# Plain and seven-product pairs in the up projections of a fused block: a first part all plain, and the sums of two pairs made in the down projection

**Profile.** The page is one execution under the profiler, slowest core; times in us unless marked ns, Lnnn a source line. Parts: engine busy times, 40 slices in busy tenths (PEclk is TensorE's granted clock), DMA queues, the critical chain, the costliest instruction groups (busy, mean ns, idle before and its releaser), DMA issues.

```text
span 2870.3 us, 42000 instructions
## 1 busy us (share of the span) xinstructions
PE 2782.4 (97%) x16287; PEld 2423.6 (84%) x16287; DVE 1728.1 (60%) x2519; ACT 1492.5 (52%) x2387; POOL 1640.6 (57%) x930
## 2 busy tenths in 40 slices
PE   9999999999999999999999999789999999999998
PEld 7877777898998787789898978678989878889897
DVE  6767528485665593848485646746727556376372
ACT  6546536464545683646363544635526446455362
POOL 5435557565657577656565758526646542375554
PEclk9999999999999999999999999999999999999999
DMA  4211222233233222223223333022233322132332
GB/s 148 81 61 58 70 78 97 96 102 103 96 99 98 72 92 92 88 88 104 98 94 103 96 88 110 8 67 95 93 106 107 91 90 74 60 101 85 110 99 86
DMA packets 88934, 257.32 MB, mean 90 GB/s; under 512 B 17441, under 2 KB 22689, under 8 KB 88737
## 3 DMA queue, kind: packets, MB, share of 16 engines
q1 hardware_dynamic: 77600, 252.14, 27.3%
q10 hardware_dynamic: 11136, 2.49, 0.5%
HBM read 248.30 MB, written 2.10 MB: 87 GB/s over the span
## 4 chain that ended last, share of the span: by engine, by line
PE 70%; DVE 16%; ACT 4%; issue 4%; POOL 3%; DMA 1%; DVEq 0%; SPq 0%; ACTq 0%; POOLq 0%
PE bank L452 9%; PE bank L454 9%; PE bank L453 9%; PE bank L1570 8%; PE bank L1571 8%; PE bank L1572 8%; DVE bank L1941 2%; POOL wlo L3537 1%; PE bank L484 1%; PE bank L489 1%; PE bank L485 1%; DVE bank L2002 1%; DVE bank L1999 1%; DVE w_sy L1952 1%; PE bank L1007 1%
## 5 line engine op out<-in xcount | busy, mean ns | idle before, releaser
L3537 POOL TENSOR_TENSOR wlo<-raw,whi 128x1024 fp32r<-128x1024 f32 (+3 forms) x214 | 471.4, 2211 | 527.6 <-ACT whi L397 520.0
L397 ACT ACTIVATE whi<-raw 128x1024 fp32r<-128x1024 f32 (+3 forms) x494 | 459.1, 933 | 480.6 <-DMA raw<-in_f_dn 188.7
L452 PE MATMUL bank<-h_hi,whi 128*128 128x512 f32 x864 | 341.5, 395 | 2.2 <-ACT xbc L1216 2.2
L1840 POOL TENSOR_TENSOR wlo<-raw,whi 128x1024 fp32r<-128x1024 f32 (+1 forms) x112 | 258.5, 2324 | 138.1 <-ACT whi L397 138.1
L454 PE MATMUL bank<-h_hi,wlo 128*128 128x512 f32 x864 | 336.4, 389 | 0.0
L453 PE MATMUL bank<-h_lo,whi 128*128 128x512 f32 x864 | 336.3, 389 | 0.0
L1850 POOL TENSOR_TENSOR wlo<-raw,whi 128x1024 fp32r<-128x1024 f32 x84 | 202.5, 2410 | 146.4 <-DVE w_sy L1952 68.3
L452 PE MATMUL bank<-w_act_hi,whi 128*128 128x512 f32 x648 | 252.8, 390 | 1.7 <-POOL wlo L1840 1.3
L454 PE MATMUL bank<-w_act_hi,wlo 128*128 128x512 f32 x648 | 252.2, 389 | 0.0
L453 PE MATMUL bank<-w_act_lo,whi 128*128 128x512 f32 x648 | 252.1, 389 | 0.0
L1855 POOL TENSOR_TENSOR wlo<-raw,whi 128x512 fp32r<-128x512 f32 x84 | 109.0, 1298 | 192.5 <-DVE bank L1941 192.5
(11 more groups left out here) (589 smaller groups left out, 7965.1 us busy)
## 6 DMA issues: line engine op xcount, KB each, us to landing
raw<-in_f_up SPq DMA_DIRECT2D x216, 512.0 KB, 3.3
raw<-in_f_dn SPq DMA_DIRECT2D x64, 512.0 KB, 3.4
raw<-in_f_dn SPq DMA_DIRECT2D x32, 384.0 KB, 3.0
raw<-in_ssd_xbc SPq DMA_DIRECT2D x22, 512.0 KB, 3.3
raw<-in_lru_in SPq DMA_DIRECT2D x20, 512.0 KB, 3.4
raw<-in_ev_in SPq DMA_DIRECT2D x20, 512.0 KB, 3.6
raw<-in_f_dn SPq DMA_DIRECT2D x32, 320.0 KB, 3.0
raw<-in_ssd_z SPq DMA_DIRECT2D x16, 512.0 KB, 3.4
```

Of the source, the lines that this page charges most:

```text
L397: act.activation(whi[:, s, first:WIDTH[u]], raw[:, s, first:WIDTH[u]], ACT.Copy).then_inc(hi_done, 1)
L452: pe.matmul(out, wh, hi, start=kt == 0, stop=False)
L1840: pool.tensor_tensor(wlo[:, s, 0:WIDTH[u]], raw[:, s, 0:WIDTH[u]], whi[:, s, 0:WIDTH[u]].bitcast(F32), ALU.subtract).then_inc(split_done, 1)
L3537: pool.tensor_tensor(wlo[:, s, 0:n], raw[:, s, 0:n], whi[:, s, 0:n].bitcast(F32), ALU.subtract)\
```

**Timings so far.**

| | before |
|---|---|
| median of three runs | 2876.74 us |
| profiled execution, its own time | 2872.08 us |
| its span in the trace | 2870.3 us |
| TensorE (PE) busy | 2782.4 us, 97% of the span |
| VectorE (DVE) busy | 1728.1 us, 60% |
| GpSimd (POOL) busy | 1640.6 us, 57% |
| ScalarE (ACT) busy | 1492.5 us, 52% |
| mean granted TensorE clock | 0.989 of full speed |
| chain of work that ended last | PE 70%, DVE 16%, ACT 4%, POOL 3% |

**Reference program.**

```python
def conv_ffn(u, w_up, conv_w, conv_b, w_down):      # first block, D_FF = 4096, two FFNs
    hcv = causal_dwconv(u @ w_up, conv_w, conv_b)   # 3 taps, on both halves
    g, v = hcv[..., :D_FF], hcv[..., D_FF:]
    return (gelu(g) * v) @ w_down

def conv_ffn_2(hn, w_in, conv_w, conv_b, w_out):    # second block, D_FF_2 = 2816, two FFNs
    a, u = split(hn @ w_in, 2)
    a = causal_conv(a, conv_w) + conv_b             # 3 taps, on one half
    return (silu(a) * u) @ w_out
```

**Patch.** In the first two FFNs the number of plain pairs goes from six to eight, so that part 0 has no seven-product pair. The sums of the first two pairs (so far of one) of each later part are formed during the last three tiles of the down projection before it. ScalarE's copies `act_p1` of a part's first pair and `act_p7` of its second are issued earlier, in all four FFNs. GpSimd's low halves of tokens (`t_low`) and of activations (`low`) are interleaved in another order with those of the weights. The rest renames buffer slots for the new count and guards loops that can now be empty.

```diff
-            PLAIN = 6
             def __init__(self, *args):
+                self.PLAIN = 8 if self.taps == 2 else 6
...
             def slot(self, a, j):
                 n = self.n(a, j) - self.s0
-                return n % 2 if n else 2
+                return n % 2 if n or self.taps == 2 else 2
...
             def act_uu(self, act, a, j):
-                if n - self.s0 >= 3:
+                if n - self.s0 >= 4 - self.taps:
                     m_p5.wait(act, n - 1)
...
+            def act_sums(self, act, a, j):
+                self.act_v(act, a, j)
+                self.act_uu(act, a, j)
+                self.act_y(act, a, j)
...
# act(): plain pairs, then the loop over the seven-product pairs of a part
-                    if j == self.PLAIN - 2:
+                    if j == self.PLAIN - 2 and self.taps == 1:
-                        self.act_v(act, 0, self.PLAIN)
-                        self.act_uu(act, 0, self.PLAIN)
-                        self.act_y(act, 0, self.PLAIN)
+                        self.act_sums(act, 0, self.PLAIN)
...
-                        if j < last:
+                        ahead = a > 0 and j == 0
+                        if j < last and not ahead:
                             if self.taps == 2:
                                 u = self.highs(u, up.u0 + 2 * j + 4)
+                            if j == first + 1:
+                                self.act_p7(act, a, j)
                             self.act_v(act, a, j + 1)
                             u = self.highs(u, up.u0 + 2 * j + 4)
+                            if j == first:
+                                self.act_p1(act, a, j)
                             self.act_y(act, a, j + 1)
-                        if j > first:
+                        if j > first and (j > first + 1 or j == last):
                             self.act_p7(act, a, j)
                         if j >= 2 and j - 2 >= first - 1:
                             self.act_out(act, a, j - 2)
-                        self.act_p1(act, a, j)
+                        if j > first or j == last or ahead:
+                            self.act_p1(act, a, j)
                         u = self.highs(u, up.u0 + 2 * j + RING)
                         if j < last:
-                            self.act_uu(act, a, j + 1)
+                            if not ahead:
+                                self.act_uu(act, a, j + 1)
...
                     if dn is not self.dn[-1]:
                         u = self.highs(u, nxt + 2)
-                        self.act_v(act, a + 1, 0)
+                        self.act_sums(act, a + 1, 0)
                         u = self.highs(u, nxt + 3)
-                        self.act_y(act, a + 1, 0)
+                        self.act_sums(act, a + 1, 1)
                         u = self.highs(u, nxt + 4)
-                        self.act_uu(act, a + 1, 0)
...
# pool()
-                for n in (3, 1, 2, 4):
-                    self.t_low(pool, n)
+                self.t_low(pool, 3)
+                self.lows(pool, u0 + 12, u0 + 2 * self.PLAIN - 1)
+                self.t_low(pool, 1)
+                self.lows(pool, u0 + max(12, 2 * self.PLAIN - 1), u0 + 2 * self.PLAIN)
+                self.t_low(pool, 2)
+                self.t_low(pool, 4)
...
                     if self.taps == 2:
                         u = self.dn[a].u0
-                        if self.apart(a, last - 2):
-                            self.low(pool, a, last - 2)
-                        self.lows(pool, u, u + 2)
-                        self.low(pool, a, last - 1)
-                        self.low(pool, a, last)
+                        for k in range(3):
+                            self.lows(pool, u + k, u + k + 1)
+                            if self.apart(a, last - 2 + k):
+                                self.low(pool, a, last - 2 + k)
...
# dve()
-                    if j == self.PLAIN - 2:
+                    if j == self.PLAIN - 2 and self.taps == 1:
                         self.sums(dve, 0, self.PLAIN)
...
                     for j in range(first, last + 1):
-                        if j < last:
+                        ahead = a > 0 and j == 0
+                        if j < last and not ahead:
                             self.sums(dve, a, j + 1)
...
-                        if not final and t == KD - 2:
-                            self.sums(dve, a + 1, 0)
-                            self.low_v(dve, a + 1, 0)
-                            self.low_u(dve, a + 1, 0)
+                        if not final and t >= KD - 3:
+                            if t < KD - 1:
+                                self.sums(dve, a + 1, t - KD + 3)
+                            if t != KD - 2:
+                                self.low_v(dve, a + 1, t // (KD - 1))
+                                self.low_u(dve, a + 1, t // (KD - 1))
```

More of the change, by code:

```diff
@@ L1551, in v_place, with v_slot @@
                 return 0 if g < v else 1
+            def v_slot(self, j):
+                return (j + self.PLAIN) % 2
             def value(self, a, j):
-                return self.m.v[:, j % 2, :] if self.seven(a, j) else plain_v[0 if j < 5 else 1][:]
+                return self.m.v[:, self.v_slot(j), :] if self.seven(a, j) else plain_v[0 if j < 5 else 1][:]
             def halves(self, m):
@@ L1581, in tokens_ready @@
             def tokens_ready(self, pe, a, j, k):
-                if a == 0 and j == self.PLAIN:
+                if self.n(a, j) == self.s0:
                     t_lo.wait(pe, 7 * self.t0 + k)
@@ L1707, in act_p7 @@
                     act.wait_ge(self.cv, self.v0 + 2 * (j + self.prev[a] - 1))
-                act.activation(self.m.v[:, j % 2, 256:512], self.gz(a, j)[0], ACT.Copy).then_inc(r_p7.sem, 1)
+                act.activation(self.m.v[:, self.v_slot(j), 256:512], self.gz(a, j)[0], ACT.Copy).then_inc(r_p7.sem, 1)
             def act_p1(self, act, a, j):
@@ L1716, in act_u2 @@
                 m_p6.wait(act, self.n(a, j) + 1)
-                act.activation(self.m.v[:, j % 2, 0:256], self.xy(a, j)[0], ACT.Copy).then_inc(r_u2.sem, 1)
+                act.activation(self.m.v[:, self.v_slot(j), 0:256], self.xy(a, j)[0], ACT.Copy).then_inc(r_u2.sem, 1)
             def act_z(self, act, a, j):
@@ L1815, in act @@
                             self.act_tap(act, a, j - 1)
-                    self.act_z(act, a, last)
-                    self.act_gate(act, a, last - 1)
-                    self.act_out(act, a, last - 1)
+                    if first <= last:
+                        self.act_z(act, a, last)
+                        self.act_gate(act, a, last - 1)
+                        self.act_out(act, a, last - 1)
                     self.act_tap(act, a, last)
@@ L1897, in pool @@
                         u = self.dn[a].u0
-                        if self.apart(a, last - 2):
-                            self.low(pool, a, last - 2)
-                        self.lows(pool, u, u + 2)
-                        self.low(pool, a, last - 1)
-                        self.low(pool, a, last)
+                        for k in range(3):
+                            self.lows(pool, u + k, u + k + 1)
+                            if self.apart(a, last - 2 + k):
+                                self.low(pool, a, last - 2 + k)
                         if a < len(self.pairs) - 1:
-                            self.lows(pool, u + 2, self.up[a + 1].u0)
+                            self.lows(pool, u + 3, self.up[a + 1].u0)
                     elif a == 0:
@@ L1966, in c21 @@
             def c21(self, dve, a, j):
-                d, c21 = self.gz(a, j)[0], self.m.v[:, j % 2, 0:256]
+                d, c21 = self.gz(a, j)[0], self.m.v[:, self.v_slot(j), 0:256]
                 r_u2.wait(dve, self.n(a, j) + 1)
@@ L1974, in c11_c12_c22 @@
                 c11, c12 = self.halves(self.m.tg[:, j % 2, :])
-                c22 = self.m.v[:, j % 2, 256:512]
+                c22 = self.m.v[:, self.v_slot(j), 256:512]
                 m_p5.wait(dve, n + 1)
@@ L2068, in dve @@
                             self.conv(dve, a, j - 1)
[L2069 to L2073, removed]
+                    if first <= last:
+                        self.gated(dve, a, last - 1)
+                        self.c21(dve, a, last)
+                        if self.taps == 1:
+                            self.low(dve, a, last - 1)
+                        self.c11_c12_c22(dve, a, last)
                     self.conv(dve, a, last)
                     self.gated(dve, a, last)
-                    if self.taps == 1:
+                    if not self.apart(a, last):
                         self.low(dve, a, last)
@@ L3637, in _ @@
             ffn0.pool(pool, u)
-            u = squares(ffn0.dn[-1].u0 + 2, ffn0.dn[-1], ffn_post0.stat, norm1.stat)
+            u = squares(ffn0.dn[-1].u0 + 3, ffn0.dn[-1], ffn_post0.stat, norm1.stat)
             u = lows(u, l_in[0][0].u0 + RING)
@@ L3665, in _ @@
             ffn1.pool(pool, u)
```

(2 more changed lines are left out.)

**Effect.** Change in run time: -0.93%.

The changed kernel takes 2848.53 us in the median (2846.3 to 2851.64), the kernel before 2876.38 us. The medians are 27.9 us apart. The ratio is 0.9907, with a 95% interval from 0.9890 to 0.9924, which is between 21.9 and 31.6 us less. The profiled execution took 2851.64 us, its span is 2849.9 us.

What follows compares the result with a forecast made beforehand. The prediction took TensorE to set the time, with losses at seams between stages. Savings of 13.6 us (part 0) and 4.4 us (later starts), less 2 us for new waits, made 16 us: 2860 us, range 2853 to 2869.

Steps and rivals of the forecast that it cites:

- Part 0, two plain pairs for two seven-product pairs: Part 0, first two FFNs: two plain pairs cost 21.6 us in place of 28.4, saving 6.8 us each, 13.6 us in both.
- One link: Part 0, first two FFNs: TensorE stands still 4.33 us until VectorE's low half of an earlier pair frees a bank.
- some 5 us: Part 0: VectorE's work on the sums of the first seven-product pair, formed before the low half that TensorE awaits.
- The starts of parts 1 to 3: First two FFNs: earlier ScalarE copies and second-pair sums moved into the down projection cut TensorE's waits, saving 4.4 us in both.
- the 3.3 us: Starts of parts 1 to 3: TensorE's waits for two ScalarE copies, 1.8 and 1.5 us over an FFN.
- The way to a slower kernel: Six part starts: ScalarE copies the first pair's product too late, 7.6 us each, giving 2906 us; slower by over 0.2%: 0.04.
- The 2 us for new short waits: Behind the last plain pair or at the part starts: new short waits, 2 us set against the saving.
- nothing for the last two FFNs: Last two FFNs: no cost was set against the saving there.

**Why the prediction was wrong.**

The prediction said faster, which was right, but by some 16 us (2860 us), with 2853 us as the lower end of the range; measured were 27.9 us and 2848.53 us. The main cause of the measured outcome is that TensorE's stops at three kinds of seams in the first two FFNs went away. By the first pair of traces that is 27.6 us: 13.8 us in part 0, 9.7 us in parts 1 to 3 and 4.1 us in the down projections. By a second pair of traces of the same kernels it is 26.2 us.

- **Part 0, two plain pairs for two seven-product pairs: right.** The forecast was 13.6 us for both FFNs, from the length of the old stretch less that of two plain pairs. The traces show 13.8 us (12.9 us in the second pair), and with this part of the change alone 14.5 us. The stop of 4.3 us and the lowered clock behind it (0.88 granted over those 28.4 us, between the levels of 2.4 and 1.2 GHz; 1.00 after) are gone, and no stop came behind the last plain pair. One link was off. The forecast had TensorE wait until VectorE's low half of an earlier pair (L2017) frees a bank. In the kernel before, TensorE's next weight load starts at 490.60 us, when that low half has been done for 0.7 us, and just behind VectorE's next instruction, the low half of the pair's own weight sum (L1957), for which these matmuls wait too:

```profile
489.25 0.68 DVE L2017 TENSOR_TENSOR w_act_lo<-bank,w_act_hi 128x512 fp32r<-128x512 f32 x1
489.85 0.68 DVE L1957 TENSOR_TENSOR w_sx_lo<-bank,w_sx_hi 128x512 fp32r<-128x512 f32 x1
490.60 0.19 PEld L1570 LDWEIGHTS bank<-w_t_hi,w_sx_hi 128*128 128x128 f32 x1 [4.72 <-DVE w_act_lo L2017]
```

  The second FFN shows the same, with the weight load 0.07 us behind the end of that instruction. Both low halves stand behind the sums in VectorE's queue (4.0 us of sums, where the forecast said some 5 us), so plain pairs remove either wait.
- **The starts of parts 1 to 3: the mechanism was right, the size was not.** The step that failed was "I count two thirds of the 3.3 us, 4.4 us in both FFNs". The six parts became 9.7 us shorter, 1.6 us each, and the same 9.8 us came with this part of the change without the plain pairs. Two errors lie in it. The waits were gone entirely, where the forecast counted two thirds of them without giving a reason. And the list of waits, from which the 3.3 us were taken, is too small a price: it counts idle time from the end of the last matmul, which in this trace lies 0.28 us behind its start though the next one starts after 0.12 us. The stop in part 1 of the kernel before, in the timeline of TensorE:

```profile
565.50 0.28 PE L1571 MATMUL bank<-w_b_lo,w_sy_hi 128*128 128x256 f32 x1
565.62 0.28 PE L1572 MATMUL bank<-w_b_hi,w_sy_lo 128*128 128x256 f32 x1
566.50 0.36 PE L1570 MATMUL bank<-w_t_hi,w_sy_hi 128*128 128x256 f32 x1 [0.59 <-ACT w_tg L1713]
566.69 0.28 PE L1571 MATMUL bank<-w_t_lo,w_sy_hi 128*128 128x256 f32 x1
```

The row says 0.59 us of idle time. By the starts, 565.62 to 566.50 us is 0.88 us where 0.12 would do, and the next step is 0.19 us: 0.83 us lost. The second stop, 0.48 us by the row, loses 0.71 us in the same way (matmuls start at 573.64, 574.40 and 574.59 us). Both together are 1.5 us in each part, or 9.2 us in six, nearly all of the 9.7 us. The Trainium skill, "Perfetto Trace Analysis", section "Tensor Engine Instruction (MATMUL, LD_WEIGHTS)", says that a profile estimates the end of a TensorE instruction from its size and a delay instead of observing it; what this trace shows fits that and does not prove it: rows of 0.28 us start 0.12 us apart and so overlap by 0.16 us.
- **The cause within that term.** The forecast named the early copies first and the sums of the second pair as an addition. With the early copies and the sums of one pair alone ahead, the six parts were only 1.7 us shorter in all than before, and the stop had moved to the third pair. The other 8.0 us hang on the second pair's sums, which give ScalarE and VectorE a lead: ScalarE's copy for the third pair ends 23.9 us after the start of part 1 with them and 25.3 us without. The way to a slower kernel that the forecast named, ScalarE held up at the part starts by the second pair's sums, did not come: in the first two FFNs no wait of TensorE for ScalarE's copies is left.
- **The down projections: a term that was missing.** The forecast gave them nothing. In the kernel before TensorE stopped once in each of the eight, at the third weight unit, and lost 0.4 to 0.8 us. With GpSimd's old order put back into the changed kernel, they took 2.4 to 2.7 us longer of the some 4 us gained; GpSimd then waits up to 4.65 us for an activation before it splits that unit. The change fills that wait with the split. Of the rest, 0.9 us are in the two down projections behind part 0, which also lose their stop with plain pairs in front and GpSimd's old order.
- **The 2 us for new short waits, and nothing for the last two FFNs.** No new stop came in the first two FFNs. The last two are 1.6 us faster in the first pair of traces. But the mixer behind the second FFN, whose code is untouched, takes 347.3 and 349.3 us in the two traces of the changed kernel, against 343.6 and 344.1 us before; this cost was not foreseen at all.
- **What the traces leave open.** The stages add up to 20.4 us in the first pair of traces, below the interval of 21.9 to 31.6 us, and to 22.0 us in the second, at its lower end. The profiled executions of the changed kernel are its slowest, 2851.64 and 2852.99 us against 2846.3 to 2849.34 us for the others, and the first of the kernel before, 2872.08 us, lies below all four times behind its median (2872.36 to 2877.19 us). In the first pair, 4.0 us are a stretch of lowered clock in the attention mixer, which the kernel before shows in its second trace too. Some microseconds of the median's 27.9 are not seen in any trace.

**What to carry to other kernels.**

Price a stop of TensorE by the distance of matmul starts less the distance in the stream, not by the idle time that a list of waits shows: stops of 0.5 to 0.6 us by the list cost 0.7 to 0.8 us here, and they came twelve times in two FFNs. Check, too, that the instruction which a list of waits names ended just before the stop did; here the one named had been done for 0.7 us. Work for the first items of a stage that hangs on nothing in that stage belongs into the idle time of the stage before; taking an instruction earlier on a loaded engine's queue only moved the stop one item on. Where an in-order engine has to wait for a late operand, put the independent work whose result is needed next in front of that wait.

**What the runs showed of the hardware that had not been expected.**

Issuing transfers took longer in the changed kernels, at a place that the change does not touch. ScalarE issues four transfers of tables in the mixer behind the second FFN. Its timeline in the second profile of the kernel before (ACTq is the sequencer that issues):

```profile
1700.37 0.65 ACTq L2620 DMA_DIRECT2D braw<-in_s_b  x1
1701.05 2.55 ACTq L2621 DMA_DIRECT2D ccp<-in_s_c  x1
...
1703.63 1.29 ACTq L2620 DMA_DIRECT2D braw<-in_s_b  x1
1704.95 1.20 ACTq L2621 DMA_DIRECT2D ccp<-in_s_c  x1
1706.19 0.21 ACT L2623 ACTIVATE lbv<-lbv 128x8 f32<-128x8 f32 x1 [3.92 <-issue]
```

and in the second profile of the changed kernel:

```profile
1673.38 0.65 ACTq L2640 DMA_DIRECT2D braw<-in_s_b  x1
1674.07 4.05 ACTq L2641 DMA_DIRECT2D ccp<-in_s_c  x1
...
1678.14 1.40 ACTq L2640 DMA_DIRECT2D braw<-in_s_b  x1
1679.57 2.89 ACTq L2641 DMA_DIRECT2D ccp<-in_s_c  x1
1682.51 0.21 ACT L2643 ACTIVATE lbv<-lbv 128x8 f32<-128x8 f32 x1 [7.22 <-issue]
```

The wait of TensorE that follows, in the list of waits of that trace:

```profile
PE bank L452 <- POOL wlo L3557: 2.8, 1, 2.8
```

The four issues take 5.8 us from first start to last end before and 9.1 us after (1700.37 to 1706.15, 1673.38 to 1682.46). ScalarE's next weight splits, and GpSimd's behind them, come later by as much, and TensorE waits 2.8 us. The two traces of the kernel before have the short form. The six traces of changed kernels have longer issues and a wait of 1.8 to 3.0 us, also those that keep only one half of the change. What the issues wait for, no row shows, and the cause stays open.

The granted clock of TensorE fell to half for 6.8 to 10.2 us inside the attention mixer in four of the eight traces: once in the two of the kernel before, in both of the changed kernel, and in the kernel with the plain pairs alone. Those four took 276.1 to 277.2 us there, the other four 273.2 to 273.6 us. The stops of TensorE just before the fall, 0.4 to 0.6 us each, stand in the same way in the first trace of the kernel before, where the clock stayed at 1.00; why it fell in one and not in the other is open.
